# Sparse attention heads in pairs: value products that alternate between the two halves of TensorE's columns

### What is the reference?

```python
kc = compress(k_c, cmp_pe[0], cmp_w1[0], cmp_w2[0])     # blocks of 32 tokens, stride 16
vc = compress(v_c, cmp_pe[1], cmp_w1[1], cmp_w2[1])     # silu((blocks + pe) @ w1) @ w2
...
p_c = jax.nn.softmax(jnp.where(valid_c, s_c, NEG_INF), axis=-1)
o_c = jnp.einsum('bghqn,bngd->bqghd', p_c, vc)
...
o_s = jnp.einsum('bghqm,bgqmd->bqghd', jax.nn.softmax(s_s, axis=-1), v_sel)
o_w = jnp.einsum('bghqs,bsgd->bqghd', jax.nn.softmax(..., axis=-1), vw)
return gb[..., 0, None] * o_c + gb[..., 1, None] * o_s + gb[..., 2, None] * o_w
```

### What does the change do?

Four things change, all around the sparse stage.

1. Value products go by pairs. `pair_values(k, br)` issues, for each of the four key tiles, the matmul of head 2k into columns 0 to 63 and then that of head 2k+1 into columns 64 to 127. `compressed_values(k)` does the same over 31 rows each, with `vc` and `pc_t` now held twice, at partitions 0 and 64. Branch 0 of pair k stands in step 2k+2, branch 1 in step 2k+3, both after score tile 1 of branch 1. One 128-row result per pair replaces two of 64 rows on ACT and DVE.
2. The transposed probabilities get three buffers, given out by `PROBS_T`.
3. The query pieces are four and four, always after the third score tile of branch 0.
4. The compression alternates keys (columns 0 to 63) and values (columns 64 to 127); the second layer of the values is done twice, once for each half of the partitions. To make room, some small tiles lie over others (`dist_c` over columns of constants that are no longer read, `z`, `cw2` and `pe_bias` over the transposed probabilities).

```diff
+PROBS_T = [[0, 1, 2, 0], [2, 1, 0, 2]]
...
-            for kv in range(2):
-                for l in range(16):
-                    m = e.matmul(out[0:HD, kv:kv + 1], cw1[:, kv, l, :], col("pe", 16 * kv + l), start=l == 0, stop=l == 15)
+            for l in range(16):
+                for kv in range(2):
+                    m = e.matmul(out[64 * kv:64 * kv + 64, 0:1], cw1[:, kv, l, :], col("pe", 16 * kv + l), start=l == 0, stop=l == 15)
...
-            for kv in range(2):
-                to = out[0:HD, 4 * NCMP * kv:4 * NCMP * (kv + 1)].rearrange("p (g n) -> p g n", g=4)
-                for l in range(16):
+            for l in range(16):
+                for kv in range(2):
+                    to = out[64 * kv:64 * kv + 64, 0:4 * NCMP].rearrange("p (g n) -> p g n", g=4)
                     tokens = kv_c[:, kv, :, l:l + CMP_STRIDE * (NCMP - 1) + 1:CMP_STRIDE]
                     m = e.matmul(to, cw1[:, kv, l, :], tokens, start=l == 0, stop=l == 15)
...
-            for g in range(4):
-                m = e.matmul(out[0:NCMP, HD * g:HD * g + HD], z[:, 1, g, :], cw2[:, 1, :], start=True, stop=True)
+            for half in range(2):
+                for g in range(4):
+                    m = e.matmul(out[64 * half:64 * half + NCMP, HD * g:HD * g + HD], z[HD:P, g, :], cw2[HD:P, :], start=True, stop=True)
...
+            def pair_values(k, br):
+
+                out = psum[7]
                 if br == 0:
-                    before = holder[7] if n == 0 else ("no", n - 2)
+                    before = holder[7] if k == 0 else ("no", k - 1)
                     if before in emptied:
                         w.wait_ge(*emptied[before])
-                    place["no", n], holder[7] = 7, ("no", n)
+                    place["no", k], holder[7] = 7, ("no", k)
                 for b, tiles in enumerate(BANK_TILES):
-                    w.wait_ge(*nsa_act("pt", n, br, b))
+                    for n in (2 * k, 2 * k + 1):
+                        w.wait_ge(*nsa_act("pt", n, br, b))
                     for j in tiles:
                         wd, a = T - j * P, PLACE[j]
-                        m = e.matmul(out[:, j * P:T], v_tm[:, j, 4 * br + g, :], probs_t[br][:, a:a + wd], start=br == 0 and j == 0,
-                                     stop=br == 1 and j == 2)
-                    m.then_inc(filled.up("val", n, br, b), 1)
+                        for half in range(2):
+                            n = 2 * k + half
+                            m = e.matmul(out[64 * half:64 * half + 64, j * P:T], v_tm[:, j, 4 * br + NSA_STEPS[n][2] // 4, :],
+                                         probs_t_of(n, br)[:, a:a + wd], start=br == 0 and j == 0, stop=br == 1 and j == 2)
+                    m.then_inc(filled.up("val", k, br, b), 1)
...
             query_part(0, 0, KT)
             for n in range(16):
-                late, older = n - 1, n - 2
+                late = n - 1
                 for i in range(3):
                     branch_scores(n, 0, i)
-                if n % 2 == 1 and n < 15:
-                    query_part(n // 2 + 1, 5, 3)
-                if older >= 0:
-                    branch_values(older, 0)
-                    compressed_values(older)
+                if n < 14:
+                    query_part(n // 2 + 1, 4 * (n % 2), 4)
                 branch_scores(n, 0, 3)
                 compressed_scores(n)
                 if late >= 0:
                     compressed_transposes(late)
                     branch_transposes(late, 0)
-                if older >= 0:
-                    branch_values(older, 1)
                 for i in range(2):
                     branch_scores(n, 1, i)
-                if n % 2 == 0 and n < 14:
-                    query_part(n // 2 + 1, 0, 5)
+
+                if n >= 2 and n % 2 == 0:
+                    pair_values(n // 2 - 1, 0)
+                    compressed_values(n // 2 - 1)
+                elif n >= 2:
+                    pair_values(n // 2 - 1, 1)
                 branch_scores(n, 1, 2)
...
-            no_part(0, 0, 6)
-            branch_values(14, 0)
-            compressed_values(14)
+            no_part(0, 0, 7)
             compressed_transposes(15)
             branch_transposes(15, 0)
-            branch_values(14, 1)
-            no_part(1, 0, 6)
+            no_part(1, 0, 7)
+            pair_values(7, 0)
+            compressed_values(7)
             branch_transposes(15, 1)
-            branch_values(15, 0)
-            compressed_values(15)
-            no_part(2, 0, 6)
-            branch_values(15, 1)
-            for n in range(3):
-                no_part(n, 6, 1)
+            no_part(2, 0, 4)
+            pair_values(7, 1)
+            no_part(2, 4, 3)
...
             def branch_copy(n, br):
                 for b, wd in enumerate(BANK_WIDTH):
                     w.wait_ge(*filled("pt", n, br, b))
-                    if n >= 1:
-                        w.wait_ge(*filled("val", n - 1, br, b))
+                    user = probs_t_user(n, br)
+                    if user is not None:
+                        w.wait_ge(*filled("val", *user, b))
...
-            def result(n):
+            def result(k):
-                w.wait_ge(*filled("val", n, 1, 2))
-                e.activation(no_tiles(pair)[0][at_, :], bank("no", n)[at_, :], ACT.Copy).then_inc(nsa_act.up("o", n), 1)
+                w.wait_ge(*filled("val", k, 1, 2))
+                e.activation(no_tiles(k)[0], bank("no", k), ACT.Copy).then_inc(nsa_act.up("o", k), 1)
...
-                if older >= 0:
-                    result(older)
+                if n % 2 == 1 and n >= 3:
+                    result((n - 3) // 2)
```

More of the change, by code:

```diff
@@ L390, in build @@
         probs = [nsa_take(f"probs{i}", [P, 1280]) for i in range(3)]
-        probs_t = [nsa_take(f"probs_t{i}", [P, 1280]) for i in range(2)]
+        probs_t = [nsa_take(f"probs_t{i}", [P, 1280]) for i in range(3)]
         kv_c = at("nsa_kv_c", shared, [P, 2, 4, T])
         cw1 = at("nsa_cw1", shared + 16 * KB, [P, 2, 16, HD])
+        z = at("nsa_z", shared + 24 * KB, [P, 4, NCMP])
+        cw2 = at("nsa_cmp_w2", shared + 25 * KB, [P, HD])
+        pe_bias = at("nsa_pe_bias", shared + 26 * KB, [P, 1])
         nsa_q = [nsa_take(f"q{i}", [P, T], F32R) for i in range(3)]
@@ new lines, in pair_values, with compressed_values @@
+                    m.then_inc(filled.up("val", k, br, b), 1)
+            def compressed_values(k):
+                w.wait_ge(*nsa_act("pc_t", 2 * k + 1))
+                w.wait_ge(*nsa_act("vc", 1))
+                for half in range(2):
+                    at_ = slice(64 * half, 64 * half + NCMP)
+                    m = e.matmul(psum[7][64 * half:64 * half + 64, :], vc[at_, NSA_STEPS[2 * k + half][2] // 4, :], pc_t[at_, :],
+                                 start=False, stop=False)
+                m.then_inc(filled.up("cv", k), 1)
@@ L1383, in scalar_program @@
                     w.wait_ge(*nsa_vec("pe_bias"))
-                    for kv in range(2):
-                        a = kv * 4 * NCMP
-                        e.activation(z[:, kv, :, :].rearrange("p g n -> p (g n)"), bank("cmp")[0:HD, a:a + 4 * NCMP],
-                                     ACT.Silu, bias=pe_bias[:, kv:kv + 1]).then_inc(nsa_act.up("z", kv), 1)
-                    emptied["cmp",] = nsa_act("z", 1)
+                    e.activation(z[:, :, :].rearrange("p g n -> p (g n)"), bank("cmp")[:, 0:4 * NCMP], ACT.Silu,
+                                 bias=pe_bias[:, 0:1]).then_inc(nsa_act.up("z"), 1)
+                    emptied["cmp",] = nsa_act("z")
                 if i == 4:
@@ L1395, in scalar_program @@
                     w.wait_ge(*filled("vc"))
-                    e.activation(vc[:, :, :].rearrange("p g d -> p (g d)"), bank("vc")[0:NCMP, 0:4 * HD], ACT.Copy).then_inc(nsa_act.up("vc"), 1)
-                    emptied["vc",] = nsa_act("vc")
+                    for half in range(2):
+                        at_ = slice(64 * half, 64 * half + NCMP)
+                        e.activation(vc[at_, :, :].rearrange("p g d -> p (g d)"), bank("vc")[at_, 0:4 * HD], ACT.Copy).then_inc(nsa_act.up("vc", half), 1)
+                    emptied["vc",] = nsa_act("vc", 1)
             def queries(pair):
@@ L2153, in compressed_max, with result @@
                 e.tensor_tensor(cb, cb, m.unsqueeze(2).to_broadcast([P, 4, NCMP]), ALU.subtract).then_inc(nsa_vec.up("cdiff", n), 1)
-            def result(n):
-                pair, half, _ = NSA_STEPS[n]
-                at_ = slice(64 * half, 64 * half + 64)
-                hi, lo = no_tiles(pair)
-                w.wait_ge(*nsa_act("o", n))
-                e.tensor_tensor(lo[at_, :], bank("no", n)[at_, :], hi[at_, :].bitcast(F32), ALU.subtract).then_inc(nsa_vec.up("o", n), 1)
-                emptied["no", n] = nsa_vec("o", n)
+            def result(k):
+                hi, lo = no_tiles(k)
+                w.wait_ge(*nsa_act("o", k))
```

(2 more changed lines are left out.)

54 lines of the change are left out of this document (22 added, 32 removed), and 2 rows, old and new, of the table at.

### What does the profiler show before the change?

The page is one execution under the profiler, slowest core; times in us unless marked ns, Lnnn a source line. Parts: engine busy times, 40 slices in busy tenths (PEclk is TensorE's granted clock), DMA queues, the critical chain, the costliest instruction groups (busy, mean ns, idle before and its releaser), DMA issues.

```text
span 2819.7 us, 32073 instructions
## 1 busy us (share of the span) xinstructions
PE 2726.5 (97%) x13040; PEld 2201.4 (78%) x13040; DVE 1444.1 (51%) x2164; ACT 1035.6 (37%) x1598; POOL 202.6 (7%) x180
## 2 busy tenths in 40 slices
PE   7999899999999999999999999989999989999998
PEld 5887788888776667888888888878877768888887
DVE  6687577764455554655444544244334344544432
ACT  3676422222356563323333223222234432332321
POOL 0000100000004341000020000000001000100000
PEclk9999999999999999999999999999999979999999
DMA  7433255564310001232332333322222213223231
GB/s 279 135 120 105 75 177 174 173 209 126 101 53 16 23 8 60 83 104 91 103 92 90 98 97 97 98 80 92 98 75 90 68 38 98 90 90 104 89 103 56
DMA packets 78691, 278.87 MB, mean 99 GB/s; under 512 B 8576, under 2 KB 10944, under 8 KB 78160
## 3 DMA queue, kind: packets, MB, share of 16 engines
q1 hardware_dynamic: 78544, 276.82, 30.4%
HBM read 274.69 MB, written 2.10 MB: 98 GB/s over the span
## 4 chain that ended last, share of the span: by engine, by line
PE 92%; DVE 4%; ACT 3%; issue 1%; DMA 1%; SPq 1%; DVEq 0%; ACTq 0%
PE bank L545 26%; PE bank L546 25%; PE bank L547 25%; PE bank L946 3%; PE bank L613 1%; PE bank L615 1%; PE bank L614 1%; PE bank L927 1%; PE bank L909 1%; DVE w_lo L1621 1%; PE bank L953 1%; PE bank L488 1%; PE bank L751 1%; DMA raw<-in_hg_v 1%; PE bank L862 0%
## 5 line engine op out<-in xcount | busy, mean ns | idle before, releaser
L545 PE MATMUL bank<-h_hi,w_hi 128*128 128x512 f32 (+1 forms) x2224 | 869.0, 391 | 13.8 <-DVE h_lo L1723 6.8
L547 PE MATMUL bank<-h_hi,w_lo 128*128 128x512 f32 (+1 forms) x2224 | 860.4, 387 | 0.0
L546 PE MATMUL bank<-h_lo,w_hi 128*128 128x512 f32 (+1 forms) x2224 | 860.3, 387 | 0.0
L1621 DVE TENSOR_TENSOR w_lo<-raw,w_hi 128x1024 fp32r<-128x1024 f32 (+2 forms) x430 | 523.6, 1232 | 493.7 <-ACT w_hi L1092 493.5
L1092 ACT ACTIVATE w_hi<-raw 128x1024 fp32r<-128x1024 f32 (+2 forms) x430 | 434.9, 1032 | 408.8 <-PE bank L547 351.2
L545 PEld LDWEIGHTS bank<-h_hi,w_hi 128*128 128x128 f32 x2224 | 420.4, 189 | 102.4 <-DVE h_lo L1723 9.6
L547 PEld LDWEIGHTS bank<-h_hi,w_lo 128*128 128x128 f32 x2224 | 420.0, 189 | 85.6
L546 PEld LDWEIGHTS bank<-h_lo,w_hi 128*128 128x128 f32 x2224 | 420.5, 189 | 83.1 <-issue 0.7
L545 PE MATMUL bank<-mid_hi,w_hi 128*128 128x512 f32 (+1 forms) x770 | 290.3, 377 | 0.0
L546 PE MATMUL bank<-mid_lo,w_hi 128*128 128x512 f32 (+1 forms) x770 | 289.4, 376 | 0.0
L547 PE MATMUL bank<-mid_hi,w_lo 128*128 128x512 f32 (+1 forms) x770 | 289.4, 376 | 0.0
(11 more groups left out here) (341 smaller groups left out, 3042.1 us busy)
## 6 DMA issues: line engine op xcount, KB each, us to landing
raw<-in_up SPq DMA_DIRECT2D x88, 512.0 KB, 3.6
raw<-in_bup SPq DMA_DIRECT2D x88, 512.0 KB, 3.5
raw<-in_ada SPq DMA_DIRECT2D x80, 512.0 KB, 4.4
raw<-in_down SPq DMA_DIRECT2D x32, 512.0 KB, 3.8
raw<-in_bdown SPq DMA_DIRECT2D x32, 512.0 KB, 3.6
raw<-in_b_conv SPq DMA_DIRECT2D x24, 512.0 KB, 3.4
staged<-in_ada SPq DMA_DIRECT2D x16, 512.0 KB, 13.6
raw<-in_down SPq DMA_DIRECT2D x16, 384.0 KB, 3.4
```

The costliest lines, as they stand in the source:

```text
L545: e.matmul(out[:, tokens], hi[:, ws], x_hi, start=first and i == 0, stop=False)
L546: e.matmul(out[:, tokens], hi[:, ws], x_lo, start=False, stop=False)
L547: m = e.matmul(out[:, tokens], lo[:, ws], x_hi, start=False, stop=last and i == nk - 1)
L1621: e.tensor_tensor(w_lo[q % SPLIT_SLOTS][:, 0:n], source[:, 0:n], hi.bitcast(F32), ALU.subtract).then_inc(weights_lo.up(q), 1)
```

### How fast was the old version?

| | us |
|---|---|
| median of 3 runs (range) | 2820.86 (2819.99 to 2821.61) |
| the profiled execution's own time | 2821.42 |
| its span, first to last instruction | 2819.7 |
| PE busy | 2726.5 (97%) |
| DVE busy | 1444.1 (51%) |
| ACT busy | 1035.6 (37%) |
| POOL busy | 202.6 (7%) |

### What happened to the run time?

The kernel now needs 1.6% less time.

The changed kernel takes **2776.8 us** (median of 4 runs, 2775.27 to 2778.44), the kernel before 2820.43 in the same session (2819.44 to 2821.61). The ratio is 0.9844, with a 95% interval of 0.9833 to 0.9856. The forecast was 2776. The profiled execution took 2776.32 us, its span is 2774.6.

What follows compares the result with a forecast made beforehand. The prediction took PE's own stream to bound the kernel (busy 97% of the span). Savings of 53.7 us and costs of 9.1 gave -44.6 us against 2821.42 us, a forecast of 2776 us, range 2764 to 2790.

Steps and rivals of the forecast that it cites:

- Values and compressed values, -44.8: Sparse stage: value products of two heads overlap in different column halves, halving 89.6 us, 44.8 us faster.
- Position bias -2.0: Position bias: 3.96 us of one-column matmuls are halved, 2.0 us faster.
- compression -6.9: Compression: 64 records in 13.71 us are halved if each half reads for itself, 6.9 us faster.
- the one-reader rival: Compression: both halves share one reader, so nothing is saved there; 2783 us, chance 0.15.
- The values' second layer, at most +0.6: Second layer of the values, done twice: at most its 0.63 us again, 0.6 us slower.
- Steps 2 to 13 and the pair's own wait, 0: Transposes' wait for DVE's scaling, and pair values' wait for ACT's copies: both stay covered, 0 us.
- Step 0, +3.0 and +1.7: Step 0: uncovered wait for DVE to free a bank, 3.0 us slower, and a clock fall behind it, 1.7 us.
- Steps 14 and 15, +3.8: Steps 14 and 15: the values that covered the wait for DVE are gone, 1.9 us each, 3.8 us slower.
- Strict order of starts: Value products: each start is held until its predecessor in program order has started; 2789 us, chance 0.06.
- halves in turn: All paired products: halves do not overlap, nothing is saved and the uncovered waits remain; 2830 us, chance 0.04.
- compressed values without overlap: Compressed values: products in different rows and columns do not overlap; 2784 us, chance 0.08.
- the softmax chain: Steps 2 to 13: DVE and ACT end later against PE, twelve steps lose 1 us each; 2788 us, chance 0.10.

Runs made afterwards that it cites:

- the filled one: The changed kernel with the four query pieces of step 0 moved back behind score tile 1 of the second branch; 2774.04 us, ratio 0.9837.
- the head-after-head run: The changed kernel with a pair's values issued as four tiles of head 2k, then four of head 2k+1; 2796.04 us, ratio 0.9911.
- two moves of pieces that existed anyway: The changed kernel with query pieces moved within step 0 and six output-product pieces moved into steps 14 and 15; 2766.03 us, ratio 0.9803.
- the old order of the compression: The changed kernel with bias and compression issuing all 16 products of the keys, then all 16 of the values; 2783.38 us, ratio 0.9867.
- by groups: The changed kernel with a pair's values alternating by group: tile 0 of both heads, tiles 1 and 3 of each, tile 2 of both; 2779.20 us, ratio 0.9852.
- the compression by fours: The changed kernel with the compression alternating four products of the keys and four of the values; 2777.98 us in a single run.

### Why the prediction held

Step by step, forecast against measured:

- **Values and compressed values, -44.8.** Right in its mechanism: 2.31 us a branch and 1.00 for the compressed pair. Two heads take 31.68 - 25.51 = 6.17 us less, which is 49.4 over eight pairs. Of the 4.6 above the forecast, some 1.3 are shorter waits (0.16 us a pair); the other 3.3 I put down to the entry into each value group, of which a pair now has two in place of four and which I had left uncounted. No run measured that entry alone.
- **Position bias -2.0 and compression -6.9.** Measured (783.29 - 779.48) - (780.55 - 778.67) = 1.9 and (796.93 - 783.29) - (787.68 - 780.55) = 6.5. Each half reads for itself; the one-reader rival is out. The compression gave a little less than half, since a pair of records takes 7.13 / 32 = 0.223 us and one alone took 13.64 / 64 = 0.213.
- **The values' second layer, at most +0.6.** It took 794.53 - 793.72 = 0.81 us in place of 803.51 - 802.95 = 0.56, so +0.25.
- **Steps 2 to 13 and the pair's own wait, 0.** No wait for `nsa_pc` or for `pt` copies stands there. The wait ahead of even steps' second score tile is 0.86 us, not 1.02.
- **Step 0, +3.0 and +1.7.** The wait is 2.84 us. The clock's price was too small: a mean of 0.56 over 7.25 us makes an estimated 6.4 us at the lower level (7.25 x 0.44 / 0.5), where I had taken 3.5. From the first score product to the compressed transposes of step 1 the changed kernel takes 835.42 - 817.98 = 17.44 us and the filled one 12.41, 5.0 less. Filling removed 2.84 us of wait and brought two of 0.19, so an estimated 2.6 of the 5.0 are the clock's.
- **Steps 14 and 15, +3.8: this term failed.** The waits are 2.02 us each, as forecast (1.9). But behind them the clock fell, which took another 4.0 us. I had charged step 0 for exactly this and not these two waits, though they are of nearly the same length as the 2.27 us of the earlier trace rows. The term is 8.0 in place of 3.8. As the head-after-head run shows, the fall was likely there, not certain.
- **Luck in the sum.** The values gave 4.6 us more than forecast; steps 14 and 15 cost 4.2 more, step 0 0.7 more, and the compression gave 0.4 less. These errors nearly cancel, so the sum is better than its parts.
- **The rivals.** Strict order of starts (2789) and halves in turn (2830) are excluded by the 2.31 us, compressed values without overlap by the 1.00, the softmax chain by the absence of new or longer waits in steps 2 to 13.

The rule that spoke against the change (the Trainium skill, TensorE: Matmul & The Clock Gate, Part 3, "What overlaps and what doesn't": matmuls start and end in program order) does not hold here for starts: three records of the bias start after one that stands behind them in the program. Of ends the trace shows nothing, since it models them.

### What carries over to other kernels?

Float32 products that used half of the array's columns ran here at no extra cost when a product of the other half stood near them in the stream; alternate them one by one, or at most two matmuls at a time, since behind a longer run of one half the other waits. When work goes away, ask of each wait that it had covered not only how long it is but whether the clock falls behind it, which it did not always do, and move independent pieces there: here two moves of pieces that existed anyway gave 10.8 us more. A strided moving operand is worth another layout, if it is copied anyway.

### What did the runs show of the hardware?

- TensorE starts a float32 record ahead of up to three earlier ones that wait for the other half of the columns: in the old order of the compression, its first record starts at 782.30 us and three of the bias from 782.35 on. Two heads' tiles one after the other take 3.86 us, by groups 2.36, and the compression by fours 8.09.
- Products of other rows and other columns run side by side though they write two halves of one bank: 1.00 us for the compressed values of two heads, as for one before.
- Reading every 16th float32 doubles the time of a 124-column record, in each half separately (7.13 against 3.59 us for 64) and at either clock level (16 and 17 records in 3.20 us at 0.50 and 1.00), while the same step in ACT's and DVE's reading of a bank cost nothing (584 and 685 ns either way).
- The clock fell to its lower level in or behind waits of PE in a stream that had been at 1.00, but not always: with all eight waits of 2.84 us in step 0, with 14 of 16 waits of 2.02 us in steps 14 and 15 (not with the two of the head-after-head run), and with one of twelve waits of 1.40 us ahead of the stage. It also fell during the slow reading of the compression, with PE busy throughout (0.93 from 776 to 800 us in nine profiles, 1.00 in the three without the step).
